# Expert blocks of a mixture-of-experts layer: slots of a block dealt out as 4 (r mod 16) + r div 16, and block 0's rows turned and copied ahead of the slot tables

## The diff under test

Tokens of rank r now take slot 4 (r mod 16) + r div 16 of their block: ranks 0 to 15 take slots 0, 4, 8, ..., 60, ranks 16 to 31 take slots 1, 5, ..., 61, and so on. Only the two constant rows change that a token's slot is compared with. Besides, the programs of TensorE, VectorE and ScalarE are cut in two: turning block 0 comes ahead of the table products on TensorE, and copying it out comes ahead of the rest of routing on VectorE.

```diff
+    spread = lambda a, how: a.rearrange(how, a=SLOTS // 16)
...
     for s in range(2):
-        made.done(ts(pre["from_middle"][:, SLOTS * s:SLOTS * s + SLOTS], ramp[:, 0:SLOTS], -(SLOTS - 1) / 2.0, None, ALU.add))
+        made.done(ts(spread(pre["from_middle"][:, SLOTS * s:SLOTS * s + SLOTS], "p (b a) -> p b a"), spread(ramp[:, 0:SLOTS], "p (a b) -> p b a"),
+                     -(SLOTS - 1) / 2.0, None, ALU.add))
     for s in range(2):
-        made.done(ts(pre["slots"][:, SLOTS * s:SLOTS * s + SLOTS], ramp[:, 0:SLOTS], 1.0, None, ALU.mult))
+        made.done(ts(spread(pre["slots"][:, SLOTS * s:SLOTS * s + SLOTS], "p (b a) -> p b a"), spread(ramp[:, 0:SLOTS], "p (a b) -> p b a"),
+                     1.0, None, ALU.mult))
...
+    keep["route_exps"] = lambda act: exps(act)
+    keep["route_tables"] = lambda pe: tables(pe)
+    keep["route_rest"] = lambda dve: rest(dve)
...
         mark("past", ts(of_expert[:], of_expert[:], float(E - 1), None, ALU.min))
+        keep["route_order"] = order
+
+    def rest(dve):
...
         dve.wait_ge(pe_done, TABLE_DONE)
...
+    def exps(act):
         after(act, "ratio")
...
+    def tables(pe):
+        ident = keep["const"][:, CONST["ident"], :]
         after(pe, "hot")
         for c in range(TC):
             mm = pe.matmul(tables_ps, of_slot[:, c, :], of_block[:, c].rearrange("p a b -> p (a b)"), start=(c == 0), stop=(c == TC - 1))
...
+        x_copy(0, 0)
+        keep["route_rest"](dve)
+        n_blocks = blocks(dve)
+        dve.wait_ge(keep["route_steps"], keep["route_at"]["tokens"])
         with dve.Fori(0, n_blocks, 2) as i:
...
     def _(act):
+        keep["route_exps"](act)
         n_blocks = blocks(act)
...
-        n_blocks = blocks(dve)
-        x_copy(0, 0)
-        dve.wait_ge(keep["route_steps"], keep["route_at"]["tokens"])
...
         turn_x(0, 16)
+        keep["route_tables"](pe)
         with pe.Fori(0, n_blocks, 2) as i:
```

More of the change, by code:

```diff
@@ L1786, in _, with step, mark @@
         mark("past", ts(of_expert[:], of_expert[:], float(E - 1), None, ALU.min))
+        keep["route_order"] = order
+    def rest(dve):
+        order = keep["route_order"]
+        tt, ts, stt = dve.tensor_tensor, dve.tensor_scalar, dve.scalar_tensor_tensor
+        def step(ins):
+            order.done(ins)
+            order.wait()
+        def mark(name, ins):
+            order.done(ins)
+            at[name] = order.n
+        bc = lambda a, n: a.to_broadcast([P, TT, n])
+        groups = lg[:, :, 0:N_GROUPS]
         dve.wait_ge(pe_done, TABLE_DONE)
@@ L1928, in blocks, with _, x_copy @@
         return eng.value_load(keep["n_blocks"][:], min_val=N_EXPERTS, max_val=MAX_BLOCKS)
+    @block.vector
+    def _(dve):
+        def x_copy(s, turned):
+            for g in range(2):
+                dve.wait_ge(x_turned, turned + g + 1)
+                scale = w_perm[:, 8 * g:8 * g + 8].rearrange("p (k a) -> p k a", a=1).to_broadcast([P, 8, SLOTS])
+                dve.tensor_tensor(x_t[s][:, 8 * g:8 * g + 8, :], x_ps[g], scale, ALU.mult).then_inc(x_ready, 1)
+        x_copy(0, 0)
+        keep["route_rest"](dve)
+        n_blocks = blocks(dve)
+        dve.wait_ge(keep["route_steps"], keep["route_at"]["tokens"])
+        with dve.Fori(0, n_blocks, 2) as i:
+            for u in range(2):
+                b = i + u
+                dve.wait_ge(sig_ready, b + 1)
+                dve.scalar_tensor_tensor(act_g[high, :], gate_up[low, :], rs[u][low, :], sig[low, :], ALU.mult,
+                                         ALU.mult).then_inc(gated, 1)
+                dve.wait_ge(gated, b + 1)
+                dve.scalar_tensor_tensor(h_sb[high, :], gate_up[high, :], rs[u][high, :], act_g[high, :], ALU.mult,
+                                         ALU.mult).then_inc(h_done, 1)
+                dve.tensor_copy(rs[(u + 1) % 2][:], keep["rs_table"][:, bass.ds(b + 1, 1)])
+                x_copy((u + 1) % 2, 2 * b + 2)
     @block.sync
```

## The computation

```python
g_sel = jnp.argmax(g_logits, axis=-1)                 # 1 of 4 groups
top_l, top_i = lax.top_k(e_logits, TOP_K_IN_GROUP)    # 2 of its 8 experts
expert_id = g_sel[:, None] * EXPERTS_PER_GROUP + top_i
...
order = jnp.argsort(eid)                              # 1024 assignments by expert
xs = hpad[buf_tok].reshape(n_blocks, DISPATCH_BLOCK, d)
...
def expert_block(args):
    xb, e = args
    return (jax.nn.silu(xb @ w_gate[e]) * (xb @ w_up[e])) @ w_down[e]
...
out = jax.ops.segment_sum(ys * buf_w[:, None], buf_tok, num_segments=n_tok + 1)[:n_tok]
```

## The kernel as it stood

| | us |
|---|---|
| median of 3 runs (lowest to highest) | 2871.19 (2868.44 to 2871.45) |
| the profiled execution, and its span | 2868.37, 2866.5 |
| TensorE busy over the span | 2549.9 |
| VectorE, ScalarE, GpSimd busy | 922.2, 779.4, 146.4 |
| TensorE idle before the gate product, over all blocks | 163.0, of which 149.4 ended by a DMA of the up weights |

### Profiler output for the unedited kernel

One profiled execution on the slowest core, in us unless ns is written; L12 is line 12 of the kernel. 1 busy time (PEld: TensorE's weight loads), 2 busy tenths in 40 slices (PEclk: granted clock), 3 DMA queues, 4 the chain that ended last, 5 costly groups with the idle time before them and its releaser, 6 DMA issues. The chain is left out here.

```text
span 2866.5 us, 39233 instructions
## 1 busy us (share of the span) xinstructions
PE 2549.9 (89%) x15517; PEld 1679.3 (59%) x15517; DVE 922.2 (32%) x1288; ACT 779.4 (27%) x961; POOL 146.4 (5%) x232
## 2 busy tenths in 40 slices
PE   6999999999999999998899997987788777888882
PEld 5888888887777777776788775332333323333331
DVE  5333333335554555544444233100010000010004
ACT  5444444433433344333222221111111111111111
POOL 0000000000000000000000000000000000000000
PEclk9999999999999999999899998999999999999895
DMA  5333333332222222223555425999999999999994
GB/s 151 103 104 103 103 103 103 104 99 62 76 75 75 68 74 76 75 70 101 179 145 186 126 103 216 405 407 409 409 406 411 412 411 401 401 398 409 380 399 186
DMA packets 315851, 610.92 MB, mean 213 GB/s; under 512 B 18926, under 2 KB 240490, under 8 KB 261994
## 3 DMA queue, kind: packets, MB, share of 16 engines
q1 hardware_dynamic: 304092, 568.03, 54.9%
q0 software_dynamic: 11664, 41.45, 4.0%
HBM read 585.82 MB, written 41.42 MB: 219 GB/s over the span
## 5 line engine op out<-in xcount | busy, mean ns | idle before, releaser
L2046 PE MATMUL bank<-ex_w_gate,ex_xt_sb 128*64 128x512 f32 x1024 | 479.8, 618 | 163.0 <-DMA ex_w_up<-in_expert_w_up_dram 149.4
L153 PE MATMUL in_z<-xn_hi,in_hi 128*128 128x512 f32 x1456 | 584.1, 401 | 13.4 <-DVE in_lo L185 8.1
L153 PE MATMUL in_z<-xn_lo,in_hi 128*128 128x512 f32 x1456 | 582.8, 400 | 0.0
L153 PE MATMUL in_z<-xn_hi,in_lo 128*128 128x512 f32 x1456 | 579.6, 398 | 0.0
L2048 PE MATMUL bank<-ex_w_up,ex_xt_sb 128*64 128x512 f32 x1024 | 482.6, 620 | 0.0
L2046 PEld LDWEIGHTS bank<-ex_w_gate,ex_xt_sb 128*64 128x64 f32 x1024 | 136.8, 142 | 475.3 <-issue 475.1
L185 DVE TENSOR_TENSOR in_lo<-in_raw,in_hi 128x2048 fp32r<-128x2048 f32 x122 | 289.7, 2375 | 302.4 <-ACT in_hi L180 183.5
L2010 DVE SCALAR_TENSOR_TENSOR ex_sig_gate<-bank,rs_slot,ex_sig_gate 64x512 f32<-64x512 f32 x32 | 23.8, 744 | 924.4 <-ACT ex_sig_gate L1985 924.4
L153 PEld LDWEIGHTS in_z<-xn_hi,in_hi 128*128 128x128 f32 x1456 | 274.4, 188 | 76.2 <-DVE in_lo L185 8.7
L153 PEld LDWEIGHTS in_z<-xn_lo,in_hi 128*128 128x128 f32 x1456 | 274.4, 188 | 67.4 <-issue 10.8
L153 PEld LDWEIGHTS in_z<-xn_hi,in_lo 128*128 128x128 f32 x1456 | 274.1, 188 | 63.6 <-issue 5.0
(11 more groups left out here) (439 smaller groups left out, 2897.5 us busy)
## 6 DMA issues: line engine op xcount, KB each, us to landing
ex_w_gate<-in_expert_w_gate_dram SPq DMA_DIRECT2D x128, 1024.0 KB, 15.5
ex_w_up<-in_expert_w_up_dram SPq DMA_DIRECT2D x128, 1024.0 KB, 27.5
ex_w_down<-in_expert_w_down_dram SPq DMA_DIRECT2D x128, 1024.0 KB, 26.1
in_raw<-in_w_in_dram SPq DMA_DIRECT2D x91, 1024.0 KB, 5.7
in_raw<-in_w_out_dram SPq DMA_DIRECT2D x32, 512.0 KB, 4.7
in_raw<-in_w_branch_hg_dram SPq DMA_DIRECT2D x16, 512.0 KB, 5.0
in_raw<-in_w_branch_rw_dram SPq DMA_DIRECT2D x16, 512.0 KB, 6.1
mg_gates<-scratch_gate SPq DMA_DIRECT2D x16, 512.0 KB, 3.8
```

The lines of the kernel that those rows point to most:

```text
L153: return pe.matmul(out, w[:, k, :], x[:, k, :], start=(n == 0), stop=(n == PASSES * KT - 1), skip_group_check=True)
L2046: pe.matmul(gate_up[low, :], x_t[u][:, k, :], w_gate[n][:, j, :], start=first, stop=last, skip_group_check=True)
```

## Timing with the edit

New time over old: 1.0063, so slower.

| | before | after |
|---|---|---|
| median, us (lowest to highest) | 2869.82 (2867.38 to 2871.45, 4 runs) | 2887.95 (2886.27 to 2888.47, 4 runs) |
| ratio after to before (95% interval) | | 1.0063 (1.0045 to 1.008) |
| span of the profiled execution, us | 2866.5 | 2884.4 |
| TensorE idle that a DMA of up weights ended, us | 149.4 | 168.9 |

The account below looks back on a forecast made before the run. The prediction took the expert blocks to be bound by DMA. From 2871 us it subtracted 30 us for rows dealt over all engines and 1.4 us at block 0's start, giving about 2839 us, range 2820 to 2864 us.

Parts of the forecast that it names:

- bound by DMA: Expert blocks: DMA sets the pace at a share of 1.01; TensorE, busy 157.29 of 200 us, has slack.
- about half of the slots are empty: Gathers and scatters, 1850 to 2800 us: 15.31 MB moved of 30.9 MB if full; empty slots before are the upper half.
- a load ends with its slowest engine: Weight loads in the expert blocks: each 1 MB load waits for the engine that also carries rows, 24.81 MB in 950 us.
- The step that failed: Gathers and scatters: engines assumed to take four neighbouring slots each, so dealing out saves some 39 us, of which 30 counted.
- the opposite: Expert blocks: neighbouring slots go to different engines in turn, so the kernel gets slower; chance of slower 0.07.
- fits the gap: Expert blocks: eight engines carrying all rows, at 26.1 GB/s each, were said to explain 410 GB/s against 419 to 426.
- The way to the other side: Expert blocks: slots go to engines in turn, ranks 0 to 31 crowd onto eight, 39 us added, about 2908 us.
- The start of block 0: Ahead of block 0's first product: turning and tables reordered, copy hidden behind them, first product about 1.4 us earlier than 1784.74.

## Afterwards

### Why the prediction was wrong

The main cause of the 18 us: the new deal puts the rows of a gather or scatter on few values of slot mod 16 (the slot's number modulo 16). With each rank left in the run of four neighbouring slots that the change gives it and only slot mod 16 made even, the kernel took 2855.98 us; with the runs kept and slot mod 16 crowded onto another eight values it took 2891.09 us, as against 2887.95 us for the change. With the rows spread over the partitions as in these three, the crowd costs 32 to 35 us. The cost fits DMA engines that take the slots in turn: over 32 blocks the busiest value has 128 rows instead of 79, and 49 more rows of 8 KB, once gathered and once scattered, are 803 KB, at 426/16 = 26.6 GB/s an estimate of 30 us. In the change's trace the DMA's busy share fell to 0.52 from 2356 to 2359 us, so engines do stand idle while others work. That the 16 values are the 16 engines is inferred, as the profile names no engine for a packet.

The prediction forecast 2839 us, 32 us faster. Point by point:

- That the blocks are bound by DMA and TensorE has slack was right. The rate among the blocks fell from 404 to 394 GB/s over 900 us, and TensorE's wait for up weights grew by 19.5 us, about the loss.
- That about half of the slots are empty was right: 15.31 MB of rows moved before, of 30.9 MB if all slots were full. That a load ends with its slowest engine fits the runs, as far as they can tell.
- The step that failed is the assumption that the engines divide a block's slots in runs of four neighbours. Were it so, the change and the two kernels with the same runs would take the same time; they took 2887.95, 2855.98 and 2891.09 us. What counted was slot mod 16, as if the slots were dealt one by one in turn. Slots in order of rank were therefore nearly even already (81 rows on the busiest value, where the change has 128), and what was meant to deal the rows out crowded them. The prediction said that the trace did not show this step, and still gave the opposite 0.07.
- That the assumed crowd "fits the gap" between 410 GB/s among the blocks and 419 to 426 with weights alone was the false support. At least a part of the gap comes from something else: with slot mod 16 the same for every rank and only the odd ranks of two sixteens swapped, which spreads the rows over the partitions, the loop ran at 407 instead of 404 GB/s over 900 us. The rest of the gap was not explained. One number that agrees with a mechanism is no test of it.
- The way to the other side, neighbouring slots going to different engines in turn, had the mechanism that fits, at 39 us against 32 to 35 measured. It gave 2908 us because it left out what the same deal gives back: it spreads the rows over the groups of partitions (four neighbours and the four 32 further on). Swapping the odd ranks of two sixteens, which spreads them nearly as far with slot mod 16 unchanged, took 13 us off (2856.16 against 2868.88 us for the kernel before on that chip), and the change's own runs with slot mod 16 even took 15 us off. Some 15 won and 32 to 35 lost give the 18 us. The two prices hold along this path alone: where the partitions were crowded too, the crowd by slot mod 16 cost nothing more (2912.31 against 2914.6 us).
- The start of block 0 was predicted 1.4 us earlier. The first product started 14.3 us after block 0's gather was issued instead of 15.3, and the first scatter followed the gather after 43.4 us instead of 45.6, since TensorE also reached its higher clock sooner. In the kernel's time it cannot be seen: with the program order alone the kernel took 2870.72 us against 2871.01, and its runs vary by 5 us.

### What to carry to other kernels

Before dealing rows out over DMA engines, find out how a transfer deals them: two kernels that differ only in a permutation, one crowded by each rule, settle it in one run, while a bandwidth gap in the profile does not. A permutation of slots changes several balances at once, here slot mod 16 and the groups of partitions; keep one fixed while changing the other. Of the deals tried, the two that were as even in slot mod 16 as order of rank and spread over the partitions were the fastest, 2856 us, 0.45 to 0.5% below order of rank, from nothing but two constant rows.

### What the runs showed of the hardware

The group of partitions that the rows of a gather and scatter touch counts for more than was expected. Even blocks use partitions 0 to 63 of the buffers and odd blocks 64 to 127. With slot mod 16 the same for every rank, moving ranks 16 to 31 by 16 partitions, so that they lie 32 behind ranks 0 to 15, raised the busiest group from 96 to 128 rows over its 16 blocks, and the time from 2868.88 (the kernel before on the same chip) to 2914.6 us. The Trainium skill's page "SBUF — State Buffer", in "Door 1: The DMA port swizzle", says that four neighbouring partitions and the four 32 further on share one DMA port; these runs agree, with 46 us. In that kernel 24 of the 900 windows of 1 us from 1850 to 2750 us have a DMA share under 0.7, against 4 before and none where both slot mod 16 and the partitions were spread.

The size is only in part explained. 32 rows more, gathered and scattered, are 524 KB, an estimate of 20 us if a group passes the 26.6 GB/s that an engine moved with weights alone. But if every block waits for its own busiest group, the blocks of both halves add up: 187 rows in order of rank and 256 here, and 69 rows more are 1.13 MB, an estimate of 42 us. In the same way the odd ranks of two sixteens swapped (160 rows) would win 17 us, where 13 were measured, and the change's runs with slot mod 16 even (143 rows) 27 us, where 15 were. No run tested this. Nor do the two crowds add up: with slot mod 16 and the partitions both at 128 rows the kernel took 2912.31 us, no more than with the partitions crowded alone.

TensorE's granted clock rose sooner where its gap was closed. Before, it was 0.50 from 1780 to 1785 us and 0.75 in the next 5 us, after 3.25 us of idleness ahead of the first product; with the change, TensorE worked without a gap from 1776.71 us, and the clock was 0.64 and then 1.00. The two windows before, to be read beside those of the kernel after:

```profile
1780.00:1785.00 5.00, 1.75 (x15) 1.59 (x15) 2.96 (x15) 1.59 (x3) 2.31 (x4) 0.50 0.27 71
1785.00:1790.00 5.00, 5.00 (x18) 1.58 (x18) 0.00 (x0) 0.00 (x0) 0.00 (x0) 0.75 0.11 33
```

The rows of a product of block 0 stand 0.43 us apart from 1783.77 us on, where before they stood some 0.86 us apart until 1787.33 us: the two levels of 2.4 and 1.2 GHz.
